# Loops over expert groups in a two-layer encoder, written out as straight-line code

### What does this kernel compute?

```python
def _grouped_moe(h, router_w, router_b, w_gate_up, w_down):
    t = h.reshape(bsz * seq, d)
    scores = jax.nn.sigmoid((t @ router_w).astype(jnp.float32))
    ...
    y = jnp.zeros_like(t)
    for e in range(N_EXPERTS):
        gu = t @ w_gate_up[e]
        hid = jax.nn.silu(gu[:, :D_EXPERT]) * gu[:, D_EXPERT:]
        y = y + gates[:, e:e + 1] * (hid @ w_down[e])
    return y.reshape(bsz, seq, d)

for i in range(DEPTH):
    ...
    h = _rmsnorm(x, norm_g[i, 1]) * (1 + sc2) + sh2
    x = x + g2 * _grouped_moe(h, router_w, router_b, moe_w_gate_up[i], moe_w_down[i])
return _rmsnorm(x, final_g)
```

### What was edited?

Five loops over groups become loops of the program that writes the code: each pass is written out, its waits have constant values, and the slice of slot_of and the addresses of the transfers are constants.

```diff
--- before.py
+++ after.py
@@ -304,7 +304,7 @@
 
             def load_groups(first, m0, groups):
 
-                with sp.Fori(0, groups) as g:
+                for g in range(groups):
                     for j in range(MOE_GRAN):
                         sp.wait_ge(low_ready, g * MOE_GRAN + (m0 + j + 1))
                         sp.dma_start(ring[:, (first + j) % RING].rearrange("p k n -> p (k n)"),
@@ -637,7 +637,7 @@
                             gather_gates(layer, g + 1)
 
                 group(0, True)
-                with pe.Fori(1, GROUPS) as g:
+                for g in range(1, GROUPS):
                     group(g, False)
                 scatter(GROUPS - 1)
 
@@ -914,7 +914,7 @@
                 gathered_up(0)
                 gathered_high(0)
                 group(0, True)
-                with act.Fori(1, GROUPS) as g:
+                for g in range(1, GROUPS):
                     group(g, False)
                 take_output(GROUPS - 1)
 
@@ -1053,7 +1053,7 @@
             def add_outputs(layer):
 
                 base = 4 * (GROUPS - 1) * layer
-                with pool.Fori(0, GROUPS - 1) as g:
+                for g in range(GROUPS - 1):
                     for i in range(4):
                         t, cols = i // 2, slice((i % 2) * 512, (i % 2 + 1) * 512)
                         pool.wait_ge(scatter_term, g * 4 + (base + i + 1))
@@ -1383,7 +1383,7 @@
                 def choose(g):
 
                     for t in range(TT):
-                        ins = dve.tensor_scalar(sel[:, t, :], iota, slot_of[:, t, bass.ds(g, 1)], None, ALU.is_equal)
+                        ins = dve.tensor_scalar(sel[:, t, :], iota, slot_of[:, t, g:g + 1], None, ALU.is_equal)
                     ins.then_inc(sel_ready, 1)
 
                 scale_x(stage)
@@ -1469,7 +1469,7 @@
                 gathered_low(0, (1,))
                 find_gates()
                 group(0, True)
-                with dve.Fori(1, GROUPS) as g:
+                for g in range(1, GROUPS):
                     group(g, False)
                 take_output(GROUPS - 1)
```

### What did one profiled run look like?

The page is one execution under the profiler, slowest core; times in us unless marked ns, Lnnn a source line. Parts: engine busy times, 40 slices in busy tenths (PEclk is TensorE's granted clock), DMA queues, the critical chain, the costliest instruction groups (busy, mean ns, idle before and its releaser), DMA issues.

```text
span 1175.5 us, 14618 instructions
## 1 busy us (share of the span) xinstructions
PE 1081.4 (92%) x5448; PEld 905.2 (77%) x5448; DVE 925.0 (79%) x843; ACT 695.5 (59%) x611; POOL 258.2 (22%) x144
## 2 busy tenths in 40 slices
PE   2899999898999999999969989999799999999995
PEld 2897885776887887878748887988588878788784
DVE  6788575566989989899855687585779898998988
ACT  3644465444767776667645453444467776677665
POOL 0875343210003003030002377442000030300300
PEclk9999999897999999999979999999999999999998
DMA  9857787471988988889845656656449898898981
GB/s 386 350 235 302 309 318 305 177 286 39 374 329 314 360 326 335 324 321 363 313 161 195 272 227 257 259 202 236 179 175 369 316 329 337 322 372 304 338 335 57
DMA packets 46838, 332.21 MB, mean 283 GB/s; under 512 B 5184, under 2 KB 5440, under 8 KB 7104
## 3 DMA queue, kind: packets, MB, share of 16 engines
q1 hardware_dynamic: 46784, 331.48, 73.8%
HBM read 330.41 MB, written 1.05 MB: 282 GB/s over the span
## 4 chain that ended last, share of the span: by engine, by line
PE 71%; DVE 12%; issue 8%; ACT 5%; POOL 2%; DMA 1%; DVEq 0%; SPq 0%; ACTq 0%; POOLq 0%
PE ps L586 22%; PE ps L391 20%; PE ps L608 11%; PE ps L413 8%; DVE w_low L283 3%; PE ps L520 3%; ACT w_high L277 2%; DMA ring<-stream_dram 1%; PE ps L595 1%; PE ps L486 1%; POOL ada_acc L1014 1%; DVE ada_acc L1099 1%; PE ps L370 1%; POOL area L1025 1%; PE ps L538 1%
## 5 line engine op out<-in xcount | busy, mean ns | idle before, releaser
L283 DVE TENSOR_TENSOR w_low<-ring,w_high 128x2048 fp32r<-128x2048 f32 x262 | 623.7, 2396 | 122.3 <-ACT w_high L277 120.2
L277 ACT CAST w_high<-ring 128x2048 fp32r<-128x2048 f32 x262 | 499.5, 1913 | 210.6 <-PE ps L391 67.7
L1014 POOL TENSOR_TENSOR ada_acc<-ada_acc,ring 128x1024 f32<-128x1024 f32 x40 | 113.1, 2829 | 298.5 <-DVE ada_acc L1099 147.3
L586 PE MATMUL ps<-w_high,h_high 128*128 128x512 f32 x512 | 161.1, 396 | 2.3 <-DVE w_low L283 1.6
L586 PE MATMUL ps<-w_low,h_high 128*128 128x512 f32 x512 | 158.2, 390 | 0.0
L586 PE MATMUL ps<-w_high,h_low 128*128 128x512 f32 x512 | 157.9, 390 | 0.0
L1060 POOL TENSOR_TENSOR x<-x,scratch 128x512 f32<-128x512 f32 x12 | 15.4, 1304 | 505.5 <-DVE scratch L1433 505.5
L586 PEld LDWEIGHTS ps<-w_high,h_low 128*128 128x128 f32 x512 | 96.1, 188 | 20.5
L586 PEld LDWEIGHTS ps<-w_low,h_high 128*128 128x128 f32 x512 | 96.1, 188 | 20.4
L586 PEld LDWEIGHTS ps<-w_high,h_high 128*128 128x128 f32 x512 | 93.5, 188 | 22.8 <-DVE w_low L283 2.4
L413 PE MATMUL ps<-h_high,w_high 128*128 128x256 f32 x320 | 91.3, 285 | 3.7 <-ACT area L776 3.7
(11 more groups left out here) (198 smaller groups left out, 1516.6 us busy)
## 6 DMA issues: line engine op xcount, KB each, us to landing
ring<-stream_dram SPq DMA_DIRECT2D x310, 1024.0 KB, 5.7
rows<-gate_bias_dram SPq DMA_DIRECT2D x4, 512.0 KB, 8.7
x<-x_dram SPq DMA_DIRECT2D x1, 1024.0 KB, 7.1
out_dram<-xn SPq DMA_DIRECT2D x2, 512.0 KB, 2.6
area<-decay_dist_dram SPq DMA_DIRECT2D x1, 512.0 KB, 13.4
rows<-final_g_dram SPq DMA_DIRECT2D x1, 512.0 KB, 4.9
const<-const_dram SPq DMA_DIRECT2D x1, 384.0 KB, 12.6
area<-mix_w_dram SPq DMA_DIRECT2D x1, 256.0 KB, 4.2
```

Of the source, the lines that this page charges most:

```text
L277: act.copy(w_high[:, m % SPLIT], ring[:, n % RING]).then_inc(high_ready, 1)
L283: dve.tensor_tensor(w_low[:, m % SPLIT], ring[:, n % RING], w_high[:, m % SPLIT].bitcast(F32), ALU.subtract).then_inc(low_ready, 1)
L586: last = pe.matmul(ps[:, 2 * (e % 2) + h, :], a[:, k, 0:P], w[:, m % SPLIT, kc, h * 512:(h + 1) * 512], start=(k == 0 and i == 0), stop=(k ...
L1014: pool.tensor_tensor(acc, acc, ring[:, ADA_OF[job, kp] % RING, 1, :], ALU.add).then_inc(ada_pool, 1)
```

### How long did it take before?

| | us |
|---|---|
| time, median of 3 (range) | 1175.89 (1174.38 to 1178.04) |
| the profiled execution: span | 1175.5 |
| PE busy | 1081.4 (92%) |
| DVE busy | 925.0 (79%) |
| ACT busy | 695.5 (59%) |
| POOL busy | 258.2 (22%) |
| share of PE on the chain that ended last | 71% |
| instruction transfers, both queues | 54 packets, 0.73 MB |

### Faster or slower?

Run time stayed within half a per cent, up by 0.18%.

| | before | after |
|---|---|---|
| time, median us (range, 20 runs each) | 1175.77 (1173.04 to 1178.04) | 1177.76 (1175.30 to 1179.38) |
| ratio of after to before | | 1.0018, 95% interval 1.0011 to 1.0024 |
| the profiled execution: span, us | 1175.5 | 1176.3 (its own time 1178.11) |
| instruction fetches on queue q8 | 35 | 46 |

The kernel became 0.18% slower: by the ratio 2.1 us, with an interval of 1.3 to 2.8 (0.0011 and 0.0024 of 1175.77). The time of an execution lies some 1.8 us above its span, in the kernel before as in the kernel after, so the span of 1175.5 us before is not that execution's own time.

What follows compares the result with a forecast made beforehand. The prediction took TensorE to bound the kernel where the change acts. From 1175.9 us it subtracted 1.5 us, six loop passes of about 0.25 us of register instructions on ACT and DVE, giving 1174.4 us, between 1170.5 and 1178.5.

Steps and rivals of the forecast that it cites:

- the tail of the program: End of the program: the forecast gave it no term; its sum was only 1175.9 - 1.5 = 1174.4 us.
- a gain of 1.5 us: Expert loop, where PE waits behind the ACT and DVE chain: six passes of about 0.25 us each saved.
- TensorE bounds the expert stages, and its jump and computed waits cost nothing that can be seen.: One expert group's stretch: 33.60 us with 33.60 us of PE work, in straight-line group 0 and the loop's first pass alike.
- Straight-line code is fed as fast as the loop.: PE's instruction supply in the expert groups: straight-line group 0 takes the same 33.60 us as the loop's first pass.
- Register instructions make up 0.25 to 0.4 us of the gaps on ScalarE and VectorE at a group's start, and six passes of 0.25 us give 1.5 us.: Group start, chain over ACT and DVE: estimated register cost in two gaps, winnable only where PE waits behind the chain.
- ScalarE's gap of 0.48 us: Group start: ACT said to start the first h_high copy 0.48 us after its release, 510.81 to 511.29.
- VectorE's gap: Group start: DVE starts w_low 0.21 us after its last multiply ends, 520.63 to 520.84.
- TensorE's wait behind the chain: Before the first hidden block's turn: 5.7 us over 6 loop passes, 0.95 us each, the only place to win.
- GpSimd, SyncE and the computed slice are off the path.: GpSimd, SyncE and the computed slice of slot_of: off the path, with no term in the sum.
- The strongest way to the other side is a fetch that comes late and stalls PE, about 1180 us.: Longer programs fetched during busy transfers: two to three PE stalls on the path, about 1180 us; slower by over 0.3%: 0.13.
- PE's stall of 8.1 us: After the loop, before L378: one late fetch left PE idle 8.1 us, of which 1 to 2 us on the chain.

### Why the prediction of a small gain was wrong

The main cause of the measured 2.1 us is the tail of the program. TensorE has nothing to do there but jump over a branch that is not taken and end, and the jump is held back until VectorE has added the last expert output. With its loop written out, TensorE's program fetches two 16 KB pieces of instructions around this jump in place of one, and the second falls into the last 512 KB of the output. It holds up one share of the store: in the kernel after, fifteen of the sixteen landings of the store come by 1173.87 us and the last at 1175.92, and the program ends with it. The store takes 3.3 to 4.7 us in place of 2.6 to 2.7. When the jump was made about 6 us earlier, with the same 46 fetches, the kernel took 1175.54 us against 1175.87 of the one before (ratio 0.9998, 0.9989 to 1.0007).

Two steps of the prediction failed: a gain of 1.5 us that is not there, and the tail of the program, which the sum put at nothing. The measured 1177.76 us lies inside the predicted range of 1170.5 to 1178.5, but only because the range was wide; nothing in the sum accounts for it.

- "TensorE bounds the expert stages, and its jump and computed waits cost nothing that can be seen." Right. 272.59 us of the first expert stage took 272.59 us written out, and 272.54 us of the second took 272.53.
- "Straight-line code is fed as fast as the loop." Right for the stages: PE's code was fetched nine times between 350 and 590 us in place of three, and the stage is not longer.
- "Register instructions make up 0.25 to 0.4 us of the gaps on ScalarE and VectorE at a group's start, and six passes of 0.25 us give 1.5 us." This is the term of the sum that failed, and its larger part was misread. What was taken for ScalarE's gap of 0.48 us is its first copy at work: the chain of the profile puts that stretch down to register instructions that run beside the copy, while the timeline shows ScalarE starting at its release, and the same 0.48 us between two copies with constant waits. VectorE's gap is real and went from 0.21 to 0.13 us, but it bought no time: from ScalarE's start to TensorE's next products with weights, at the end of this chain, it is 17.70 us before and 17.69 after. TensorE's wait behind the chain, in total over the six loop passes, fell from 5.7 to 5.3 us. It stayed at 5.7 with the loops of all engines but TensorE written out, and fell to 5.3 with TensorE's alone, so that 0.4 us is not ScalarE's or VectorE's. Nor did it shorten a stage: from one group to the next it is 75.56 to 75.62 us before and 75.55 to 75.63 after.
- "GpSimd, SyncE and the computed slice are off the path." With all loops but TensorE's written out the kernel took 1175.86 us against 1175.64, ratio 1.0008 (0.9999 to 1.0017): no loss that can be told from none.
- "The strongest way to the other side is a fetch that comes late and stalls PE, about 1180 us." Right that it is a fetch, wrong in whom it hurts and in its size. PE's stall of 8.1 us before the turn of xn in the second layer is 8.2 us after the change. TensorE's last jump does become a stall, 3.8 us in place of 0.34, but TensorE is off the path there: it has ended at 1171.90 us, 4 us before the store is known to have landed, and with the early jump the stall of 3.3 us is still there and the loss is not. What hurts is the fetch next to a transfer of data, at the only place where nothing follows to hide it. It had a chance of 0.13 because I looked for stalls of the engine that fetches, and not at what else is in flight when it jumps.

The Trainium skill ("Runtime: NRT & Kernel Launch", Instruction fetch mechanics) says that each sequencer refills its instruction memory in blocks of 16 KiB through a DMA queue of its own, and that a taken jump out of the window that it holds forces a fetch before execution goes on. The trace agrees in the size, 16,384 bytes for each packet of q8, and in the stall: in the written-out kernel a fetch starts 1.0 us into the last jump, which takes 3.8 us. In the kernel before the same jump takes 0.34 us, and the one fetch comes behind it.

Why the jump is over in 0.34 us in the looped program and needs a fetch in the written-out one stays open. It is not the place of the end within a 16 KB piece: with the end moved by 40 or by 160 instructions that are never executed, the kernel still had both fetches and a jump of 3.3 and 3.7 us, at 1177.54 us (ratio 1.0013) and 1177.98 us (1.0021). The delay by the second fetch differs from one profile to the next, 0.7 to 2.0 us over the 3.1 us between the last write of xn and the end. It is least (0.7) where the record of the fetch begins only as the last data of the store are done. Its mean of 1.5 us lies inside the measured interval of 1.3 to 2.8. A further small part from the other engines is not ruled out.

### What carries over to other kernels?

Writing out a loop whose body keeps its engine full gains only what the trace shows as idle time in front of that engine. Where the chain puts a stretch down to register instructions, look at the timeline first: the engine may be at work beside them, as ScalarE was here for 0.48 us. Code is fetched through the same DMA engines as data, as the one late landing of sixteen shows here, so look at where an idle engine's late jump or end brings a fetch, above all under the last store, which nothing hides. An engine that is done need not be held in front of its last jump by a wait that only the branch not taken needs; moving that wait took away the loss here, and changed nothing in the kernel whose loops were not written out (ratio 1.0000).

### What did the runs show of the hardware that was not expected?

TensorE keeps more than two 16 KB pieces of its program. The loop body is about 45 KB, an estimate from the 11 further fetches of 16 KB that the four further copies of it bring in the written-out program. In the kernel before it was fetched once in the first expert stage: q8 has three packets between 350 and 590 us, at 365.8, 389.3 and 415.2, all ahead of the first jump back at 432.3. Passes two and three ran from what was there, and the jumps back took 0.2 us.

A stretch ahead of the second expert stage has two lengths, whatever the kernel. From a group of mixing products of the gMLP (L717) to the first products of the router (L538), the chain of the kernel before reads

```profile
727.01 3.57 PE ps L717 x32
...
843.28 3.63 PE ps L538 x16
```

and that of the kernel after

```profile
727.17 3.84 PE ps L717 x32
...
842.18 3.63 PE ps L538 x16
```

116.3 us against 115.0, with a granted clock of 0.97 and 1.00 over 717 to 850 us. The same two lengths came up among kernels that differ only behind this stretch: 116.3 us in the change with the early jump and 115.0 in the change itself. The profile's spans of two kernels (1173.3 to 1176.7 here) can therefore not be compared as wholes for an effect of 2 us; the tail could be, since it has its own start in each trace.
